# Last stage of an eight-core decoder layer: where activations are turned, and a last weight slot in two parts

### Which function is being tuned?

```python
ua = oa @ w_out_a[layer]
ub = ob @ w_out_b[layer]
merged = jax.nn.sigmoid(ga) * ua + jax.nn.sigmoid(gb) * ub
h = h + merged @ w_out[layer]
hm = rmsnorm(h, norm_mlp_g[layer])
h = h + jnp.square(jax.nn.relu(hm @ w_up[layer])) @ w_down[layer]
...
h = rmsnorm(h, norm_final_g)
```

### What does the change do?

Three things change. The turn of r number f stood between the two halves of the down product f - 1; for f from 2 to 6 it now stands between the two halves of the up product f + 1, and the turn of the last r stands ahead of the last two down products instead of inside the last but one. The order of the halves among themselves and the weights in memory stay the same. And the last slot is loaded by two transfers of 512 KB, each part split for itself on ScalarE and VectorE, and TensorE waits for each part ahead of the six matmuls that use it.

```diff
--- before.py
+++ after.py
@@ -1360,10 +1360,10 @@
     steps += [("half", "wo", 1, 0), ("half", "wo", 0, 1), ("front", "wo", 1, 1)] + turn_of("hm", 0) + [("half", "wo", 1, 1)]
     steps += [("front", "up", 0, 0)] + turn_of("hm", 1) + [("half", "up", 0, 0), ("half", "up", 1, 0), ("half", "up", 0, 1), ("half", "up", 1, 1)]
     steps += [("half", "up", 2, 0)] + turn_of("r", 0) + [("half", "up", 2, 1)]
-    for f in range(1, FC):
-        steps += halves("up", f + 1) if 1 < f < FC - 1 else []
-        steps += [("half", "dn", f - 1, 0)] + turn_of("r", f) + [("half", "dn", f - 1, 1)]
-    steps += halves("dn", FC - 1)
+    steps += [("half", "dn", 0, 0)] + turn_of("r", 1) + [("half", "dn", 0, 1)]
+    for f in range(2, FC - 1):
+        steps += [("half", "up", f + 1, 0)] + turn_of("r", f) + [("half", "up", f + 1, 1)] + halves("dn", f - 1)
+    steps += turn_of("r", FC - 1) + halves("dn", FC - 2) + halves("dn", FC - 1)
     fronts = {t[1:] for t in steps if t[0] == "front"}
     turn_no = {t[1:3]: n for n, t in enumerate([t for t in steps if t[0] == "turn"])}
     using = [t[1:] for t in steps if t[0] == "half"]
@@ -1389,6 +1389,7 @@
     wide["ob"] = wide["m"] = rows.ob
     wide["hm"] = wide["oa"]
     w_hi_done, w_lo_done, w_used = rows.hi_done, rows.lo_done, s.sem("f_w_used")
+    last_loaded = s.sems("f_last_loaded", 2)
     gain_loaded, last_gain_loaded = s.sem("f_gain_loaded"), s.sem("f_last_gain_loaded")
     o_meaned, o_inverted, o_normed = s.sem("f_o_meaned"), s.sem("f_o_inverted"), s.sem("f_o_normed")
     ob_lo_done = rows.ob_lo_done
@@ -1431,6 +1432,10 @@
 
         return w_lo_done, n + 1
 
+    def tiles_of(n, part):
+
+        return high_part(n)[:, 8 * part:8 * part + 8, :], low_part(n)[:, 8 * part:8 * part + 8, :], rows.place(n)[:, 8 * part:8 * part + 8, :]
+
     def turned_rows(x, g, i):
 
         c = g % 2 * BANK
@@ -1443,11 +1448,18 @@
                 sp.wait_ge(*split_done(n - RAW2))
             sp.dma_start(rows.place(n), rows.weights(n, a)).then_inc(rows.sem(n), 16)
 
+        def load_last(part):
+            if part == 0:
+                sp.wait_ge(*split_done(N - 1 - RAW2))
+            sp.dma_start(tiles_of(N - 1, part)[2], rows.weights(N - 1, a)[:, 8 * part:8 * part + 8, :]).then_inc(last_loaded[part], 16)
+
         sp.wait_ge(gate_done, GATE_PRODUCTS)
-        for n in range(RAW2, N):
+        for n in range(RAW2, N - 1):
             load_w(n)
             if n == RAW2 + 1:
                 sp.dma_start(gain[:, :], a["norm_mlp_g"].broadcast_to([P, D])).then_inc(gain_loaded, 16)
+        load_last(0)
+        load_last(1)
         sp.dma_start(last_gain[:, :], a["norm_final_g"].broadcast_to([P, D])).then_inc(last_gain_loaded, 16)
         for half in range(2):
             c = slice(half * BANK, (half + 1) * BANK)
@@ -1498,7 +1510,7 @@
                 pe.wait_ge(lo_done, turn_no[rows, tiles] + 1)
             if slot == slot_of["dn", 0, 0]:
                 pe.wait_ge(squared, 1)
-            pe.wait_ge(*split_done(slot))
+            pe.wait_ge(w_lo_done, slot + 1 + (slot == N - 1 and tiles4[0] > 0))
             x_hi, x_lo = turned_rows(rows, tiles, 0), turned_rows(rows, tiles, 1)
             bank = blocks(bank)
             for k in tiles4:
@@ -1514,6 +1526,9 @@
                 turn(x, g)
             elif kind == "front":
                 half(x, g, i, (0, 1))
+            elif (x, g, i) == using[-1]:
+                half(x, g, i, (0, 1))
+                half(x, g, i, (2, 3))
             else:
                 half(x, g, i, (2, 3) if (x, g, i) in fronts else (0, 1, 2, 3))
 
@@ -1522,11 +1537,17 @@
         def split(n):
             if n >= N:
                 return
-            act.wait_ge(*rows.loaded(n))
+            if n < N - 1:
+                act.wait_ge(*rows.loaded(n))
             if n >= RING2:
                 act.wait_ge(*slot_used[n - RING2])
             else:
                 act.wait_ge(gate_done, GATE_PRODUCTS)
+            if n == N - 1:
+                for part in range(2):
+                    act.wait_ge(last_loaded[part], 16)
+                    act.activation(tiles_of(n, part)[0], tiles_of(n, part)[2], ACT.Copy).then_inc(w_hi_done, 1)
+                return
             act.activation(high_part(n), rows.place(n), ACT.Copy).then_inc(w_hi_done, 1)
 
         def high(x, g):
@@ -1590,6 +1611,11 @@
     def _(dve):
         def split(n):
             if n >= N:
+                return
+            if n == N - 1:
+                for part in range(2):
+                    dve.wait_ge(w_hi_done, n + 1 + part)
+                    dve.tensor_tensor(tiles_of(n, part)[1], tiles_of(n, part)[2], tiles_of(n, part)[0], ALU.subtract).then_inc(w_lo_done, 1)
                 return
             dve.wait_ge(w_hi_done, n + 1)
             dve.tensor_tensor(low_part(n), rows.place(n), high_part(n), ALU.subtract).then_inc(w_lo_done, 1)
```

### Where does the old version spend its time?

How to read it: one execution, slowest core, us unless ns; L and a number is a source line. 1 busy time by engine, 2 the same in 40 slices (tenths; PEclk the granted TensorE clock), 3 DMA queues, 4 the chain that set the end, 5 groups by cost and what they waited for, 6 DMA issues and landing times.

```text
span 705.4 us, 11412 instructions; the slowest of 8 cores (695.2 to 705.4 us)
## 1 busy us (share of the span) xinstructions
PE 677.9 (96%) x4504; PEld 643.7 (91%) x4504; DVE 507.1 (72%) x709; ACT 393.0 (56%) x601; POOL 102.1 (14%) x104
## 2 busy tenths in 40 slices
PE   4999979999999999999999999999999999999995
PEld 3999879999999999999999999999988887888884
DVE  5877888566756766675676667568688899877773
ACT  5655644554554455455445545544568766766661
POOL 2210140042014004201400420140020100000000
PEclk9999999999999999999999999999998888888887
DMA  8912223015102301510240151023699899999980
GB/s 273 316 44 85 81 71 105 3 32 153 57 2 81 120 11 33 145 34 1 81 123 8 33 144 35 1 81 100 188 320 282 246 268 311 287 297 300 279 263 30
DMA packets 23845, 93.90 MB, mean 133 GB/s; under 512 B 4576, under 2 KB 7648, under 8 KB 18160
## 3 DMA queue, kind: packets, MB, share of 16 engines
q1 hardware_dynamic: 23792, 93.17, 43.7%
HBM read 88.37 MB, written 0.52 MB: 126 GB/s over the span
## 4 chain that ended last, share of the span: by engine, by line
PE 69%; issue 21%; DVE 5%; DMA 2%; ACT 1%; SPq 1%; POOL 0%; POOLq 0%; ACTq 0%
PE banks L546 9%; PE banks L547 9%; PE banks L548 8%; PE banks L526 8%; PE banks L525 8%; PE banks L527 8%; PE banks L604 3%; PE banks L627 2%; PE banks L585 2%; PE banks L586 2%; DVE w_lo L981 1%; DMA w_raw<-in_w_units 1%; PE banks L471 1%; DVE k_stack L999 1%; PE banks L622 1%
## 5 line engine op out<-in xcount | busy, mean ns | idle before, releaser
L546 PE MATMUL banks<-w_lo,hn_hi 128*128 128x256 f32 (+1 forms) x520 | 146.9, 282 | 0.5 <-DVE w_lo L981 0.5
L547 PE MATMUL banks<-w_hi,hn_lo 128*128 128x256 f32 (+1 forms) x520 | 146.3, 281 | 0.0
L548 PE MATMUL banks<-w_hi,hn_hi 128*128 128x256 f32 (+1 forms) x520 | 146.2, 281 | 0.0
L525 PE MATMUL banks<-hn_hi,w_lo 128*128 128x344 f32 (+1 forms) x384 | 124.8, 325 | 0.0
L526 PE MATMUL banks<-hn_lo,w_hi 128*128 128x344 f32 (+1 forms) x384 | 123.3, 321 | 0.0
L527 PE MATMUL banks<-hn_hi,w_hi 128*128 128x344 f32 (+1 forms) x384 | 122.9, 320 | 0.0
L546 PEld LDWEIGHTS banks<-w_lo,hn_hi 128*128 128x128 f32 (+1 forms) x520 | 97.0, 187 | 1.4 <-issue 0.9
L548 PEld LDWEIGHTS banks<-w_hi,hn_hi 128*128 128x128 f32 (+1 forms) x520 | 97.4, 187 | 0.3
L547 PEld LDWEIGHTS banks<-w_hi,hn_lo 128*128 128x128 f32 (+1 forms) x520 | 97.1, 187 | 0.2
L981 DVE TENSOR_TENSOR w_lo<-w_raw,w_hi 128x1024 fp32r<-128x1024 f32 x58 | 73.8, 1276 | 10.4 <-ACT w_hi L680 10.0
L525 PEld LDWEIGHTS banks<-hn_hi,w_lo 128*128 128x128 f32 x384 | 72.2, 188 | 0.0
(11 more groups left out here) (219 smaller groups left out, 1477.9 us busy)
## 6 DMA issues: line engine op xcount, KB each, us to landing
hn_raw<-in_w_rows SPq DMA_DIRECT2D x32, 1024.0 KB, 11.9
w_raw<-in_w_units SPq DMA_DIRECT2D x58, 512.0 KB, 4.4
f_raw<-in_w_rows SPq DMA_DIRECT2D x10, 1024.0 KB, 9.9
att<-in_x SPq DMA_DIRECT2D x6, 512.0 KB, 11.6
rope<-rope SPq DMA_DIRECT2D x64, 43.0 KB, 1.9
first_raw<-in_w_rows SPq DMA_DIRECT2D x2, 1024.0 KB, 6.1
rope<-in_w_units SPq DMA_DIRECT2D x3, 512.0 KB, 6.4
mask<-in_w_units SPq DMA_DIRECT2D x3, 512.0 KB, 5.6
```

Source lines behind the costliest of these rows:

```text
L525: pe.matmul(out, lo(slot, k, P), x_hi, start=(k == 0), stop=False)
L546: pe.matmul(out, x_hi, lo(slot, k % 4, 2 * P), start=(k == 0), stop=False)
L547: pe.matmul(out, x_lo, hi(slot, k % 4, 2 * P), start=False, stop=False)
L548: mm = pe.matmul(out, x_hi, hi(slot, k % 4, 2 * P), start=False, stop=(k == KT - 1))
```

### What were the times without the change?

| | us |
|---|---|
| three runs | 707.94, 709.79, 768.51 |
| median | 709.79 |
| span of the profiled execution (slowest core, core 4) | 705.4 |
| spans of cores 0 to 3 | 703.1, 700.9, 700.3, 695.2 |
| spans of cores 4 to 7 | 705.4, 705.2, 702.9, 695.7 |
| mean granted clock, cores 0 to 3 | 0.998, 0.993, 0.995, 0.995 |
| mean granted clock, cores 4 to 7 | 0.954, 0.955, 0.993, 0.995 |
| PE busy, DVE busy, ACT busy on core 4 | 677.9 (96%), 507.1 (72%), 393.0 (56%) |

### What was expected?

It took the weight stream to bound core 0 and matmuls at clock 0.81 to bound core 4, the slowest. From 709.8 us, gains of 0 or up to 3 weighed to about 1: 708.7 us, range 705.0 to 711.5.

### What happened to the run time?

Faster: a run takes 0.57% less time than it did.

| | before | after |
|---|---|---|
| median us | 708.52 | 704.73 |
| lowest us | 705.96 | 700.73 |
| profiled execution, slowest core | 705.4 (core 4) | 702.8 (core 6) |
| spans of cores 0 to 7 | 703.1, 700.9, 700.3, 695.2, 705.4, 705.2, 702.9, 695.7 | 688.3, 696.0, 699.7, 692.7, 697.0, 700.5, 702.8, 693.5 |
| lowest clock of a core | 0.954 (core 4) | 0.994 (cores 6 and 7) |

Both medians are over 20 executions of each kernel. The ratio after to before is 0.9943, 95% interval [0.9927, 0.9959]: about 4 us less. The ratio leaves out executions in which one die ran clearly longer at a lower clock than the other or the whole time was far above the fastest; 18 of the 20 after the change remain. The prediction had 708.7 us, a gain of about 1 us, and a range that began at 705.0. It started from 709.8 us, the median of three executions; the median of 20 is 708.5.

What follows compares the result with a forecast made beforehand.

Steps and rivals of the forecast that it cites:

- the waits for turned activations: TensorE on core 0 waits 4.5 us for f_rt in two pieces; with r turned earlier these should go.
- the gain of the full-clock cores: Put at 2 to 4.5 us, as part is met again at slots the weight stream has yet to bring.
- a core at the low clock gains nothing: Core 4, granted 0.81, is limited by matmuls from 620 to 680 us; removed waits are off its path, gain about 0.
- its gain of 0 with one of 3 on the other cores: 709.8 - 0 where a core has the low clock, up to 709.8 - 3 where none has; weighed, about 1 us.
- the halved last slot: Said to help where gained time is met again at slots still to come; no size of its own given.

### Why was the prediction wrong?

**The main cause of the gain is the order of the last two r on ScalarE and VectorE, and it takes both.** Before the change, the last r but one was split behind the weight slot for the second half of the last but one down product, and the last r behind the last slot of all. Both slots came late from the weight stream, so both r were held long after TensorE had turned them. Six of the eight cores had the full clock in this stage. All six paused 2.65 to 3.42 us for the last r but one, ahead of the last but one down product. For the last r only core 0 paused again, 1.52 us. On the other five the granted clock fell to 0.50 behind the first pause, and TensorE, at work on slow matmuls, came to the last down product 0.06 to 1.26 us after the last r was ready. With only these two turns moved, pause and slow matmuls are gone on every core, and the kernel took 0.9946 [0.9923, 0.9969] of the time before, against 0.9943 [0.9927, 0.9959] for the whole change. With only the last moved it took 0.9992 and, measured again, 0.9970: a pause of 2.08 to 2.27 us for the last r but one stayed, with slow matmuls behind it on six of the eight cores. With all but the last moved it took 1.0025: all eight cores paused 3.48 to 4.78 us for the last r.

**What the prediction had right: the waits for turned activations would go.** It read 4.5 us of them on core 0 and put the gain of the full-clock cores at 2 to 4.5 us. From the split of the last slot to the last residual sum, the full-clock cores took 10.80 to 11.97 us before, and 7.46 to 7.70 us with the turns moved and the last slot whole: 3.1 to 4.5 us less. That the size fits is in part luck. The 4.5 us are two pauses that only core 0 has; the other five lost one pause of 2.65 to 3.42 us and the slow matmuls behind it, which the prediction didn't have.

**What is likely, and not shown: that a core at the low clock gains nothing.** The prediction said that core 4, granted 0.81 in this stage and without a pause, gains about 0. No trace shows the changed kernel at that clock. Of the 18 executions of it that the ratio uses, two had a pair of cores with a mean clock of 0.954 to 0.956, as core 4 had. Their slowest cores took 705.9 and 705.5 us, against 705.4 before, and these two executions were the longest of the 18, at 707.66 and 707.29 us. Another pair of executions points the other way: at 0.952 the slowest core took 711.1 us before, and 708.4 with the last two turns moved.

**The step that failed: taking one profiled execution for the usual one.** The prediction took core 4 for the path that sets the time, weighed its gain of 0 with one of 3 on the other cores, and came to 1 us. But in 16 of those 18 executions no core was below 0.988, and there the slowest core is one that waits for the stream and gains the 3 to 4 us. The median fell by 708.52 - 704.73 = 3.8 us. Nor was core 4's state the usual one before: the kernel before was executed again beside the experiments, and of the 47 executions that their ratios use, 13 had a pair of cores at a mean clock of 0.971 or less, and in only 9 of them was the slowest core of the execution one of that pair. Of the 4 us between the predicted time and the measured one, 1.3 us lie in the starting time (709.8 against 708.5) and the rest in the gain. The Trainium skill, page "TensorE: Matmul & The Clock Gate", section "Seeing it yourself", tells of a peak-current limiter that takes the whole die to 13/16 of the clock, 0.8125. The size agrees with the 0.81 of cores 4 and 5; "the whole die" doesn't, as from 560 to 640 us cores 6 and 7 of that die were granted 1.00, and the measurement decides.

**A smaller step that failed: the halved last slot.** The prediction said that it helps. Alone it gave 1.0004 [0.9983, 1.0025]. With the turns moved as well it is the difference between 0.9952 and 0.9943, whose intervals overlap, so no effect of its own on the time was resolved. The traces show a small one: with the turns moved and the slot whole, TensorE still waited 0.20 to 0.74 us ahead of the last half on four of the eight cores, and with the slot halved on none. On the slowest core after the change the last half but one started at 689.43, when the low part of the last r was done behind the last but one slot, and VectorE had both parts of the last slot ready at 691.65, before the last half could start.

**A cost that the prediction left out: the clock behind a pause.** On core 1 before the change TensorE paused for 3.42 us. The granted clock was 1.00 ahead of the pause (665 to 675 us), 0.50 behind it (678.9 to 684.2), then 1.00 again: 2.4 GHz, 1.2 GHz, 2.4 GHz. At 0.50 the matmuls start 0.43 us apart instead of 0.23, so the 12 of that half cost about 12 x 0.20 = 2.4 us on top of the pause. Half of this is hidden: the last r was ready only at 686.33, and the last down product started at 687.59. Five of the six full-clock cores show such slow matmuls; core 0 paused 2.95 us and its matmuls went on 0.23 us apart. The Trainium skill says of this, on the page "TensorE: Matmul & The Clock Gate", section "What's actually happening", that "the default state is throttled, and activity releases the throttle". The trace agrees with its two levels, 0.50 behind the pause and 1.00 later. With all turns but the last moved, the pause of 3.48 to 4.78 us came right ahead of the last down product, where no later wait hides the slow matmuls, which followed on seven of the eight cores (granted 0.59 in the 3.4 us behind it on core 1). That this explains why that kernel was 0.25% slower is argued, not shown.

### What carries over to other kernels?

ScalarE and VectorE take their work in the order of the program, so a small product that TensorE needs must not stand behind a large one that waits for a transfer; look at when an input was ready (here turned by 675.85) and when it was taken (split only by 681.86). When two such waits lie behind each other near the end, move both before judging either: here one alone gave between nothing and 0.3%, and the other made the kernel 0.25% slower. And before a sum is built on the slowest core of one profiled execution, look at its granted clock: if the other cores have another limit, the usual execution may be theirs. And look at how far apart the matmuls behind a pause start: a pause can cost more than its own length.

### What did the runs show of the hardware?

- The clock fell behind pauses of TensorE of 2.08 us (the last turn alone, core 3), 2.65 us (before, core 7), 2.80 us (the two-part slot alone, core 4) and 3.42 us (before, core 1): the matmuls behind them are 0.43 us apart. It stayed up for the matmuls after pauses of 2.08 us (the last turn alone, core 4), of 2.95 us (before, core 0) and of 3.48 us (all turns but the last, core 4). The length of the pause alone doesn't tell which.
- In one execution two cores of a die were granted 0.81 for nearly the whole last stage (535 to 695 us) while the other two had 1.00 (560 to 640 us), and with 0.81 the PE was busy for 60.00 of 60 us: matmuls of 512 columns started 0.26 us apart instead of 0.23, slow enough for the weight stream to keep up.
- Spans of equal cores within the profiled execution after the change differ by up to 14.5 us (688.3 to 702.8). What decides which core runs ahead wasn't tried.
